# A decoder trunk on eight cores: six conv-input tiles multiplied ahead of their LayerNorm, and a reordered query stage

### Which function is being tuned?

```python
def layer_norm(x, g, b, eps=1e-5):
    mu = jnp.mean(x, axis=-1, keepdims=True)
    var = jnp.mean(jnp.square(x - mu), axis=-1, keepdims=True)
    return (x - mu) * lax.rsqrt(var + eps) * g + b

def conv_module(x, w_in, b_in, dw_w, dw_b, ln_g, ln_b, w_out, b_out):
    h = x @ w_in + b_in
    h = h[..., :C] * jax.nn.sigmoid(h[..., C:])
    h = causal_depthwise_conv(h, dw_w) + dw_b          # 31 taps
    return jax.nn.silu(layer_norm(h, ln_g, ln_b)) @ w_out + b_out

for layer in range(2):
    y = hybrid_mixer(x, ...) if layer == 0 else conv_module(x, ...)
    x = layer_norm(ALPHA * x + y, norm_mix_g[layer], norm_mix_b[layer])
    f = (silu(x @ w_gate) * (x @ w_up)) @ w_down
    x = layer_norm(ALPHA * x + f, norm_ffn_g[layer], norm_ffn_b[layer])
```

### Which lines change?

Three things are changed.

The norm e=1. While `down0` still runs, ScalarE multiplies each finished, not yet normalised tile of rows by the gain (once into a float32r high part, once into bf16), and VectorE makes the low part. Two further columns hold gain and bias themselves, so that the product of the six first conv-input tiles (three pairs of gate and value) also gives W*gain and W*bias. TensorE multiplies these six tiles from the rows that are not normalised, with the norm's own last sums put in behind the fourth of eight feature tiles, and leaves out the `stay_busy` matmuls there. `fixed` then makes rstd * (product - mean * (W*gain)) of each pair on VectorE; W*bias is added further on. The normalised tiles are still made for the ten other conv tiles.

To make room for the new buffers the late weight slots go from 5 to 4 (10 slots in place of 11).

The query stage. The last token tile of the gMLP's v goes chunk by chunk, so that each of its four weight slots is released on its own; the sums of the query tiles are moved against the splits of the `u` weights; the query parts of the core's own tokens come before those of the halo, whose subtractions are put behind the first scores; and the first logits wait for their own query parts alone.

```diff
-LATE_SLOTS = 5
+LATE_SLOTS = 4
+PRE_TAP = 6
...
-                used = (sems["gv_full"], 2)
+                used = (sems["gv_used"], i + 1)
...
+    EARLY_NORMS = (1,)
+    EARLY_AT = {4: 0, 7: 1}
...
+        def token_major_by_chunk(cs, t, out, n, per):
+            for j, c in enumerate(cs):
+                for part in range(3):
+                    for k in range(j * per, (j + 1) * per):
+                        cut = ((k % per) * n, (k % per + 1) * n)
+                        x, w = (x_r[:, part, k, t * P:(t + 1) * P], hi_part(c, *cut)) if part < 2 else (
+                            x_b[:, k, t * P:(t + 1) * P], lo_part(c, *cut))
+                        last = nc.tensor.matmul(out, x, w, start=(k == 0 and part == 0), stop=(k == KT - 1 and part == 2))
+                last.then_inc(gv_used, 1)
+            return last
...
             q = [qs_h[:, x, kv * G:(kv + 1) * G, :].rearrange("p g q -> p (g q)") if halo else qs_m[:, x, kv * G + g, :]
                  for x in range(2)]
             n_sel = SEQ - halo * P
+            if u < G + 1:
+                pe.wait_ge(q_lo, 8 if halo else 2 * (g % 2) + 2)
...
-        pe.wait_ge(q_lo, 8)
...
+        def early_products(e):
+
+            items = EARLY_ITEMS[e]
+            t, w = NORM_T[e], NORM_T[e] + 2
+            for item in items:
+                if item is not items[-1]:
+                    bank(lin_bank[item], (sum_done, STEP[item] + 1))
+
+            def product(item, k):
+                c = chunks[item]
+                if k == 0:
+                    pe.wait_ge(*c.hi)
+                nc.tensor.matmul(ps[:, lin_bank[item], 0:2 * w], hi_part(c, k * P, (k + 1) * P),
+                                 pre_hl(t, k).rearrange("p h t -> p (h t)"), start=(k == 0), stop=False)
+            for k in range(KT):
+                if k == 4:
+                    norm_squares(e)
+                pe.wait_ge(pre_lo, early_count(e, k + 1))
+                if k == 0:
+                    pe.wait_ge(pre_rests, 2 * EARLY_NORMS.index(e) + 2)
+                for item in items[:-1]:
+                    product(item, k)
+            bank(lin_bank[items[-1]], (sum_done, STEP[items[-1]] + 1))
+            for k in range(KT):
+                product(items[-1], k)
+            pe.wait_ge(pre_bf, early_count(e, KT))
+            for item in items:
+                c = chunks[item]
+                wait_lo(c)
+                for k in range(KT):
+                    last = nc.tensor.matmul(ps[:, lin_bank[item], 0:w], lo_part(c, k * P, (k + 1) * P), pre_b[t][:, k],
+                                            start=False, stop=(k == KT - 1))
+                last.then_inc(lin_full, 1)
...
 # ScalarE, query stage
-        for t in range(4):
-            upto(after(("u", t)), act)
-            lo_copy(("q", t), scale=-SCALE)
+        lo_copy(("q", 0), scale=-SCALE)
+        upto(after(("u", 1)), act)
+        lo_copy(("q", 1), scale=-SCALE)
+        lo_copy(("q", 2), scale=-SCALE)
+        upto(after(("u", 2)), act)
+        lo_copy(("q", 3), scale=-SCALE)
         lo_copy(("gates", 0))
...
+        def early_parts(e, k):
+
+            t, g = NORM_T[e], col("norm_g", NORM_PARAM[e] * KT + k)
+            nc.scalar.mul(pre_hl(t, k)[:, 0, 0:t], norm_tile(e, k), g).then_inc(pre_hi, 1)
+            nc.scalar.mul(pre_b[t][:, k, 0:t], norm_tile(e, k), g).then_inc(pre_bf, 1)
...
 # VectorE, query stage
+        upto(after(("u", 0)), dve)
+        total(("q", 0), q_f[:, 0, :], scale=-SCALE)
+        upto(after(("u", 1)), dve)
+        total(("q", 1), q_f[:, 1, :], scale=-SCALE)
+        total(("q", 2), q_f[:, 2, :], scale=-SCALE)
+        upto(after(("u", 2)), dve)
+        total(("q", 3), q_f[:, 3, :], scale=-SCALE)
         total(("gates", 0), g_sum[:])
...
+        for n in range(4):
+            if n == 2:
+                upto(after(("u", 3)), dve)
+                total(("u", 0), u_f[:, 0, :])
+                total(("u", 1), u_f[:, 1, :])
+            query_rest(n)
...
         adds(0, 0, 1, 2)
+        for n in range(4, 8):
+            query_rest(n)
...
+        def early_rest(e, k):
+
+            t = NORM_T[e]
+            dve.wait_ge(pre_hi, early_count(e, k + 1))
+            nc.vector.scalar_tensor_tensor(out=pre_hl(t, k)[:, 1, 0:t], in0=norm_tile(e, k), scalar=col("norm_g", NORM_PARAM[e] * KT + k),
+                                           in1=pre_hl(t, k)[:, 0, 0:t], op0=ALU.mult, op1=ALU.subtract).then_inc(pre_lo, 1)
...
+        def fixed(e, f):
+
+            t, x = NORM_T[e], sum_f[:, (2 * f) % 4:(2 * f) % 4 + 2, :]
+            dve.wait_ge(sum_done, STEP[EARLY_ITEMS[e][2 * f + 1]] + 1)
+            for n in range(2):
+                if e == 1:
+                    nc.vector.tensor_tensor(x[:, n, t + 1:t + 2], x[:, n, t + 1:t + 2],
+                                            col("conv_b_in", KT * (1 - n) + f), ALU.add).then_inc(dve_step, 1)
+                    steps[0] += 1
+                ins = nc.vector.scalar_tensor_tensor(out=x[:, n, 0:t], in0=mean[:, 0:t], scalar=x[:, n, t:t + 1], in1=x[:, n, 0:t],
+                                                     op0=ALU.mult, op1=ALU.subtract)
+                if n:
+                    dve_wait(ins)
+                else:
+                    mark(ins)
+            nc.vector.scalar_tensor_tensor(out=x[:, :, 0:t], in0=x[:, :, 0:t], scalar=-1.0,
+                                           in1=rstd[:, 0:t].unsqueeze(1).broadcast_to([P, 2, t]),
+                                           op0=ALU.mult, op1=ALU.mult).then_inc(pre_fixed, 1)
+
         def norm(e):
 
             t = NORM_T[e]
+            if e in EARLY_NORMS:
+                early_rest(e, KT - 1)
+                upto(after(BEHIND[e], AT_ONCE - 1), dve)
             dve.wait_ge(ln_mean, 2 * e + 1)
...
+                if e in EARLY_NORMS and k in EARLY_AT:
+                    early_total(e, EARLY_AT[k])
...
                 for c in range(KT):
-                    sums(c)
+                    if c not in EARLY_AT.values() or not is_early(("conv_gate", c)):
+                        sums(c)
+                    if is_early(("conv_gate", c)):
+                        fixed(1, c)
```

More of the change, by code:

```diff
@@ L250, in build @@
     late_hi, late_lo = [], []
+    pre_rest, pre_b = {}, {}
     for at in range(LATE_SLOTS):
+        if at == 2:
+            at_rest = o + n
+            for t in (TM, TX):
+                pre_rest[t], o, n = sb(f"pre_rest_{t}", [P, KT - PRE_TAP, 2, t + 2], F32R, at_rest)
+                pre_b[t], o, n = sb(f"pre_b_{t}", [P, KT, t + 2], BF16, o + n)
         t, o, n = sb(f"late_hi_{at}", [P, CHUNK], F32R, o + n)
@@ L300, in build @@
     h_f = over("h_f", [P, 4, TX])
-    sum_f = over("sum_f", [P, 4, TX])
+    sum_f = over("sum_f", [P, 4, TX + 2])
     silu_f = over("silu_f", [P, 2, TX])
@@ L307, in build, with pre_hl @@
     rstd = over("rstd", [P, TX])
+    at_tap = region[0] + (TAP_SLOTS - 1) * LAGS * TAP_STEPS * BAND * 4
     tap_w = over("tap_w", [P, TAP_SLOTS, LAGS, TAP_STEPS, BAND])
+    pre_tap = {t: sb(f"pre_tap_{t}", [P, PRE_TAP, 2, t + 2], F32R, at_tap)[0] for t in (TM, TX)}
+    assert PRE_TAP * 2 * (TX + 2) <= LAGS * TAP_STEPS * BAND
+    def pre_hl(t, k):
+        return pre_tap[t][:, k] if k < PRE_TAP else pre_rest[t][:, k - PRE_TAP]
     assert region[0] <= nc.sbuf_usable_end
@@ L448, in build, with is_early, early_count, early_fixed @@
         linear_ahead.append(int(paced))
+    def is_early(item):
+        return item in EARLY_OF
+    EARLY_ITEMS = {e: [(f"{n}{m}", f) for f in range(AT_ONCE // 2) for n in pair]
+                   for e, (pair, m) in {0: (("gate", "up"), 0), 1: (("conv_gate", "conv_value"), ""), 3: (("gate", "up"), 1)}.items()
+                   if e in EARLY_NORMS}
+    EARLY_OF = {item: e for e, items in EARLY_ITEMS.items() for item in items}
+    def early_count(e, k=0):
+        return KT * EARLY_NORMS.index(e) + k
+    def early_fixed(item):
+        return pre_fixed, AT_ONCE // 2 * EARLY_NORMS.index(EARLY_OF[item]) + item[1] + 1
+    def width(item):
+        return tokens(item[0]) + (2 if is_early(item) else 0)
+    def norm_cols(e, k0, k1):
+        at = COLS["norm_g"][0]
+        return cols[:, at:at + 8 * KT].rearrange("p (x n k) -> p n k x", x=2, n=4)[:, NORM_PARAM[e], k0:k1, :]
     def conv_ahead(c, pairs):
@@ L823, in norm_squares @@
             square_share(e, KT - 1).then_inc(ln_sums, 1)
-            if e < 4:
+            if e < 4 and e not in EARLY_NORMS:
                 for step in ((ln_var, e + 1), (ln_sd, e + 1), (ln_rstd, e + 1), (ln_t, KT * e + 1)):
@@ L854, in tensor_program @@
             if layer:
-                linear(*((f"conv_{n}", c) for c in range(AT_ONCE // 2) for n in ("gate", "value")))
+                if 1 not in EARLY_NORMS:
+                    linear(*((f"conv_{n}", c) for c in range(AT_ONCE // 2) for n in ("gate", "value")))
                 def taps(c):
@@ L989, in query_parts @@
         out = []
-        for r in range(2):
-            rows = slice(r * DH, (r + 1) * DH)
```

(82 more changed lines are left out.)

96 lines of the change are left out of this document (56 added, 40 removed).

### Where does the old version spend its time?

The page is one execution under the profiler, slowest core; times in us unless marked ns, Lnnn a source line. Parts: engine busy times, 40 slices in busy tenths (PEclk is TensorE's granted clock), DMA queues, the critical chain, the costliest instruction groups (busy, mean ns, idle before and its releaser), DMA issues.

```text
span 551.1 us, 12066 instructions; the slowest of 8 cores (546.2 to 551.1 us)
## 1 busy us (share of the span) xinstructions
PE 513.8 (93%) x4692; PEld 451.9 (82%) x4692; DVE 433.1 (79%) x811; ACT 376.4 (68%) x715; POOL 31.5 (6%) x85
## 2 busy tenths in 40 slices
PE   7999999969999997999999998999889889997994
PEld 6557898756676786999999997999879789996893
DVE  4753423558999788999997997899847899998795
ACT  4553324467888667899888675975648879988753
POOL 2110000151100001000000001100000100000000
PEclk9999999999999999999999999999999989999898
DMA  8980457589422069699998696477602099999951
GB/s 230 334 221 0 150 119 120 152 154 170 136 78 70 9 181 318 191 318 334 340 297 266 187 318 237 156 256 206 186 3 78 5 296 336 339 323 325 310 173 38
DMA packets 39844, 109.64 MB, mean 199 GB/s; under 512 B 3667, under 2 KB 14803, under 8 KB 39619
## 3 DMA queue, kind: packets, MB, share of 16 engines
q1 hardware_dynamic: 39040, 106.41, 63.4%
q0 software_dynamic: 640, 2.09, 1.8%
q10 hardware_dynamic: 108, 0.38, 0.2%
HBM read 108.26 MB, written 0.60 MB: 198 GB/s over the span
## 4 chain that ended last, share of the span: by engine, by line
PE 55%; DVE 23%; DMA 9%; issue 7%; ACT 6%; POOL 0%; ACTq 0%; SPq 0%; DVEq 0%
PE ps L650 19%; PE ps L657 9%; DVE w_lo L419 6%; PE ps L556 4%; DMA late_raw<-in_weights 4%; PE ps L584 4%; DVE late_lo L419 3%; PE ps L763 3%; PE ps L749 3%; DMA w_raw<-in_weights 3%; DVE tap_w L1478 2%; PE ps L566 2%; PE ps L590 2%; DMA onehot<-in_bucket_onehot 2%; ACT w_hi L408 1%
## 5 line engine op out<-in xcount | busy, mean ns | idle before, releaser
L419 DVE TENSOR_TENSOR w_lo<-w_raw,w_hi 128x1024 bf16<-128x1024 f32 x62 | 75.5, 1232 | 20.4 <-ACT w_hi L408 20.2
L408 ACT CAST w_hi<-w_raw 128x1024 fp32r<-128x1024 f32 (+1 forms) x64 | 65.2, 1033 | 8.9 <-DMA w_raw<-in_weights 8.5
L650 PE MATMUL ps<-act_r,w_hi 128*128 128x320 f32 (+1 forms) x336 | 60.2, 317 | 2.0 <-DVE q_f L1350 2.0
L419 DVE TENSOR_TENSOR w_lo<-late_raw,w_hi 128x1024 bf16<-128x1024 f32 x47 | 56.8, 1220 | 5.5 <-ACT w_hi L408 5.3
L650 PEld LDWEIGHTS ps<-act_r,w_hi 128*128 128x128 f32 (+1 forms) x336 | 49.7, 186 | 3.0 <-DVE q_f L1350 2.4
L408 ACT CAST w_hi<-late_raw 128x1024 fp32r<-128x1024 f32 x47 | 48.5, 1043 | 3.2 <-DMA late_raw<-in_weights 3.2
L419 DVE TENSOR_TENSOR late_lo<-late_raw,late_hi 128x1024 bf16<-128x1024 f32 x41 | 49.5, 1220 | 0.1
L408 ACT CAST late_hi<-late_raw 128x1024 fp32r<-128x1024 f32 x41 | 42.3, 1043 | 1.4 <-DMA late_raw<-in_weights 1.4
L650 PE MATMUL ps<-act_r,late_hi 128*128 128x320 f32 x216 | 40.3, 320 | 1.6 <-DVE act_r L1531 0.9
L419 DVE TENSOR_TENSOR late_lo<-w_raw,late_hi 128x1024 bf16<-128x1024 f32 x31 | 37.5, 1220 | 0.6 <-ACT late_hi L408 0.4
L650 PE MATMUL ps<-h_r,w_hi 128*128 128x320 f32 (+1 forms) x192 | 31.2, 302 | 4.6 <-ACT w_hi L408 3.6
(11 more groups left out here) (248 smaller groups left out, 1109.7 us busy)
## 6 DMA issues: line engine op xcount, KB each, us to landing
w_raw<-in_weights SPq DMA_DIRECT2D x94, 512.0 KB, 6.7
late_raw<-in_weights SPq DMA_DIRECT2D x88, 512.0 KB, 6.7
nbias<-bias_scratch SPq DMA_DIRECT2D x6, 512.0 KB, 12.0
late_raw<-in_x_t SPq DMA_DIRECT2D x5, 512.0 KB, 14.4
w_raw<-in_x_t SPq DMA_DIRECT2D x3, 512.0 KB, 10.0
w<-in_w SPq DMA_DIRECT2D x1, 1024.0 KB, 19.1
nbias_late<-bias_scratch SPq DMA_DIRECT2D x2, 512.0 KB, 19.6
nbias<-bias_scratch SPq DMA_DIRECT2D x8, 112.0 KB, 10.4
```

What stands on the lines that cost most here:

```text
L408: nc.scalar.copy(out, raw).then_inc(hi_done, 1)
L419: e.tensor_tensor(lo_part(c, 0, c.cols), raw, hi_part(c, 0, c.cols), ALU.subtract).then_inc(c.lo[0], 1)
L650: nc.tensor.matmul(ps[0:m, b, 0:2 * t], hi_part(c, o_, o_ + m), x(k)[0], start=(k == 0), stop=False)
```

### How long did it take before?

| | |
|---|---|
| median of 3 runs (lowest to highest) | 553.33 us (551.33 to 556.74) |
| the profiled execution | 553.08 us, spans of the cores 546.2 to 551.1 us |
| PE busy | 513.8 us, 93% |
| DVE busy | 433.1 us, 79% |
| ACT busy | 376.4 us, 68% |
| POOL busy | 31.5 us, 6% |
| chain that ended last, by engine | PE 55%, DVE 23%, DMA 9%, issue 7%, ACT 6% |

### What did the forecast say?

It took TensorE, with holes, to bound the query stage, and nearly full VectorE beside full TensorE the convolution stage. 553.3 us less 4.3 (query stage) plus 1.5 (later convolution end) gave 550.5 us, range 545.0 to 556.5.

### What happened to the run time?

The kernel now needs 0.96% more time.

The change made the kernel slower: 562.49 us in the median of 20 runs (556.95 to 579.32) against 554.81 us (551.33 to 573.01) for the kernel before. The ratio is 1.0096, 95% interval 1.0068 to 1.0124, some 5.3 us of 553; like all ratios here it leaves out the executions in which the cores of one die were slower, at a lower clock, than those of the other. The forecast was 550.5 us.

What follows compares the result with a forecast made beforehand.

Steps and rivals of the forecast that it cites:

- The sum: Whole kernel: 553.3 us, less 4.3 for the query stage, plus 1.5 for a later convolution end, gives 550.5 us.
- The early products fill TensorE's 3.9 idle us, and the next conv tile gains about 2 us.: Norm e=1: early products fill TensorE's gap from 337.95 to 341.85 us; next conv tile gains about 2 us at most.
- The norm's sums come some 2 us later.: Norm e=1: its last sums stand behind 20 products, some 2 us later, so the normalised tiles come later.
- VectorE is given 7.4 us, its idle time takes up about 4 of them, and the stage ends 1.5 us later.: Convolution stage: low parts 2.6 us, corrections 4.8 us; idle near the norm absorbs about 4; 3.4 us later at worst.
- One weight slot less costs little.: Late weight slots: the missing slot costs little; no own term in the sum, 2 us in the slower case.
- The query stage gives 4.3 us.: Query stage: logits 5 us earlier, halo subtractions give back about 1; everything behind shifts about 4 us, summed as 4.3.
- The strongest way to the other side: VectorE passes on all 7.4 us, missing slot costs 2, query stage gives 3: 559.7 us; slower by over 1%: 0.09.

### Why was the prediction wrong?

The prediction was 550.5 us, faster by 0.5%; the kernel became 1.0% slower (ratio 1.0096). The main cause of the slowdown is the early multiplication at the norm: with that part of the change alone undone, the new query stage and the missing weight slot kept, the kernel took 0.9982 of the time before on one chip (0.9941 to 1.0023) and 0.9949 on another (0.9909 to 0.9989). It bought TensorE time in a stretch that then ran over VectorE and ScalarE, and gave VectorE more to do there and behind it. From the end of down0 to the next norm's rstd the changed kernel needs 78.9 us in its median core and that one 72.0 us, 6.9 us more. Of these, 3.7 us are the corrections by mean and rstd, since 75.2 us are left without them, and 3.2 us are what the new order in the norm costs. The sum had -4.3 us for the query stage and +1.5 us for the rest; the traces have -1.3 us at the first norm's rstd, +0.2 us in down0 and +6.9 us behind it, 5.8 us in all, beside 5.3 us by the ratio.

- **"The early products fill TensorE's 3.9 idle us, and the next conv tile gains about 2 us."** This step failed first. TensorE did run the products early, but before the change its 9.8 us on the six tiles had covered VectorE's norm work and three splits of 3.5 us. Freed of the tiles it waited 6.06 us, and the seventh tile started 18.7 us behind down0 in place of 17.0. The first taps came 24.9 us behind down0 in place of 20.7. The reading to be made was which engine would be next in the chain once the products were gone: between 334.5 and 353 us of the changed kernel the chain of waits holds no product at all.

- **"The norm's sums come some 2 us later."** The direction was right and the size was off: the rstd came 3.2 us later (6.3 us behind down0, 3.1 before). Two delays lay side by side: 20 products stood ahead of the norm's sums in TensorE's order, and VectorE's three splits, 3.5 us, were drawn ahead of its share of the norm. With the last sum put ahead of the splits the rstd stayed where it was (6.2 us), because the products still stood there and the splits had only moved to a place ahead of the mean. ScalarE's copies and VectorE's sums of two pairs inside the loop over the normalised tiles (from rstd to ScalarE's last tile 9.4 us in place of 8.3), and the cast of the seventh tile behind the table load, came on top. With that cast taken ahead the taps came 24.0 us behind down0, but the kernel was no faster (1.0103), on a chip where the changed kernel itself was not timed. The 3.2 us are as long as the delay of rstd; how they divide among these stays open.

- **"VectorE is given 7.4 us, its idle time takes up about 4 of them, and the stage ends 1.5 us later."** The two halves behave differently, and the sum hid it. The low parts of the gained rows, in down0, were all but free: down0 took 40.8 us in place of 40.6, and alone, with the old norm, they left the stretch behind down0 as it was, 72.3 us (ratio 0.9979 against 0.9949, with intervals that overlap). ScalarE's 16 multiplications, which the sum left out, are in the same figures and cost no more. The corrections were hardly taken up. Their wide instructions take 1.25 us for each pair, 3.75 us in all. Alone, with the old norm, they added 2.9 us in the median core (1.0030 against 0.9949), and taken out of the changed kernel they gave 3.7 us back. Some 0.7 to 0.8 us of each are a step that the forecast did not have: TensorE's granted clock fell in the seventh tap tile, which then took 5.4 us in place of 3.7. Of the eleven profiled kernels, it fell in 20 of 40 cores of the five with this work and in 5 of 48 of the six without. In the cores where it did not fall, the corrections cost 2.2 us alone and 2.9 us in the changed kernel. They stand in the stage where VectorE was busy 9.76 of 10 us, and idle time ahead of that stage is no credit in it. The Trainium skill, "VectorE: DVE Perf Modes", in its section on the errata of SBUF sources, gives a float32 add of N elements as (N + 151) / 0.96 ns: 324 ns for 160 and 491 ns for 320. The traces agree, with 0.32 us for an ordinary norm instruction and 0.49 us for the correction's widest one; its two others, of 160 elements and with one scalar for each partition, took 0.38 us.

- **"One weight slot less costs little."** The kernel before with that slot taken away measured 1.0022 (0.9973 to 1.0070), and its norm and convolution stage were no longer than before. Nothing of the loss is shown to come from it, though the interval of the time alone would leave room for it.

- **"The query stage gives 4.3 us."** The first part held and the second did not. The logits started 4.1 us earlier in the median core (116.7 against 120.8 us), and ScalarE's wait for the v tiles fell from 4.88 to 1.64 us; no run separates the four changes of this stage. But the next rstd, behind the attention, was only 1.3 us earlier: 210.8 us in the median core against 212.0. Over the profiled executions of all kernels here it came at 210.6 to 212.1 us with the new query stage and at 212.0 and 212.9 us with the old one, so the gain is about 1 us. Without the early products the ratios leave 1 us (within its interval) and 3 us (clear of it). In the changed kernel VectorE does the halo's four subtractions, 1.63 us, ahead of the gates and the first scaled scores. The first transposes wait 3.23 us for it, in place of 0.99 us. In another core, where this wait was 3.26 us, TensorE's granted clock was 0.50 from 125 to 130 us, the 1.2 GHz level, and of the 4.5 us that its logits had gained on a like core of the kernel before, 0.7 us were left at the third group of scores. This is read from the traces alone; no run took the subtractions away.

- **The strongest way to the other side** was named rightly in part: VectorE passes its work on, and the query stage gives less. It was put at 559.7 us with a chance of 0.09, and the range ended at 556.5; the ratio puts the change at 558.6 us on the same base. That the two lie so close is partly luck: the rival also counted 2 us for the missing slot and 2.6 us for the low parts, which are not found, and it lacks the 3.2 us of the new order in the norm. For the corrections the weight failed, not the mechanism: the row that showed VectorE at 9.76 of 10 us was on the table, and the sum still gave it 4 us of slack.

### What carries over to other kernels?

Before moving TensorE's work into its idle time, list what the other engines did while it was busy: if their work fills the same stretch, the freed time turns into a wait. Price added work by the stage in which it stands; 3.75 us on VectorE cost 2.9 to 3.7 us in a stage where it was nearly full, and 8 instructions of 0.38 us cost about 0.2 us in one where it had gaps. Look too at what a longer wait does to the clock: part of that price was a tap tile at the lower one. When work goes ahead of a reduction that starts a long chain, count it on every engine that the chain crosses, since one delay removed can leave another of the same length.

### What did the runs show of the hardware?

Idle time of TensorE has a price behind it as well: behind 6.06 us of it the granted clock was 0.50 for 4 us, and eight float32r matmuls of 320 columns took 2.47 us in place of 1.43. A shorter wait was enough in some cores and not in others of the same execution: behind one of 1.8 to 2.2 us a tap tile took 5.4 us in place of 3.7. It was rare where this wait stood alone (5 of 48 cores) and common where waits of 0.8 and 0.4 us stood in the 20 us ahead of it (4 of 8 cores in the changed kernel).

The kernel before took 554.9 us on one chip and 569.1 us on another. With its norm as before, the changed kernel had a granted clock of 1.00 from 250 to 300 us on the first and of 0.81 to 0.93 on the second. The stretch between down0 and the next norm was nearly the same on both (72.0 and 72.3 us in the median core); in it the granted clock was 1.00 for the most part on the second chip too.
